# Selected keys projected inside the loop over token tiles, fewer filler products at the norm, and 512-wide FFN sums in a decoder layer

**Profile.** How to read it: one execution, slowest core, us unless ns; L and a number is a source line. 1 busy time by engine, 2 the same in 40 slices (tenths; PEclk the granted TensorE clock), 3 DMA queues, 4 the chain that set the end, 5 groups by cost and what they waited for, 6 DMA issues and landing times.

```text
span 308.3 us, 4306 instructions; the slowest of 8 cores (304.9 to 308.3 us)
## 1 busy us (share of the span) xinstructions
PE 293.3 (95%) x1556; PEld 243.1 (79%) x1556; DVE 249.0 (81%) x373; ACT 211.4 (69%) x329; POOL 43.9 (14%) x55
## 2 busy tenths in 40 slices
PE   7999986999999999999999999999999999999991
PEld 3688866999998887688877786658788888888880
DVE  2478689995986879999997992977989889889486
ACT  3564595375777598989799962616979779779430
POOL 4003000024011510893362000000000000000000
PEclk9999997899999999999999999999999999999998
DMA  7999997024794069404848999999999999996001
GB/s 158 304 326 335 251 308 270 0 68 118 272 287 143 0 205 334 147 0 138 248 160 223 294 345 328 343 334 346 344 334 316 319 337 344 335 327 247 0 0 68
DMA packets 14949, 71.37 MB, mean 231 GB/s; under 512 B 1424, under 2 KB 1696, under 8 KB 8528
## 3 DMA queue, kind: packets, MB, share of 16 engines
q1 hardware_dynamic: 14624, 70.36, 70.0%
q0 software_dynamic: 304, 0.74, 0.9%
HBM read 70.57 MB, written 0.52 MB: 231 GB/s over the span
## 4 chain that ended last, share of the span: by engine, by line
PE 76%; DVE 13%; DMA 4%; ACT 3%; issue 2%; POOL 1%; DVEq 0%; SPq 0%; ACTq 0%
PE ps L1251 50%; PE ps L1299 7%; PE ps L1586 4%; DVE w_lo L956 4%; PE ps L1452 3%; PE ps L1439 3%; DMA w_raw<-w_q 2%; PE ps L1424 2%; ACT w_hi L725 2%; DVE pt_lo L1098 2%; DVE cx_raw L992 2%; DVE p_wc L1082 2%; PE ps L1617 1%; DMA x_raw<-x_t 1%; PE ps L1648 1%
## 5 line engine op out<-in xcount | busy, mean ns | idle before, releaser
L956 DVE TENSOR_TENSOR w_lo<-w_raw,w_hi 128x1024 fp32r<-128x1024 f32 (+3 forms) x122 | 134.3, 1147 | 21.2 <-ACT w_hi L725 20.4
L725 ACT ACTIVATE w_hi<-w_raw 128x1024 fp32r<-128x1024 f32 (+3 forms) x122 | 113.1, 983 | 12.4 <-DMA w_raw<-w_q 7.0
L1251 PE MATMUL ps<-w_hi,turned_hi 128*128 128x512 f32 x64 | 25.9, 405 | 0.7 <-DVE turned_lo L1204 0.7
L1251 PE MATMUL ps<-w_hi,turned_lo 128*128 128x512 f32 x64 | 25.1, 392 | 0.0
L1251 PE MATMUL ps<-w_lo,turned_hi 128*128 128x512 f32 x64 | 25.0, 391 | 0.0
L1098 DVE TENSOR_TENSOR pt_lo<-ps,pt_hi 128x512 fp32r<-128x512 f32 (+1 forms) x32 | 21.2, 684 | 2.7 <-ACT pt_hi L825 2.6
L1251 PE MATMUL ps<-w_hi,u_hi 128*128 128x256 f32 (+1 forms) x96 | 21.7, 321 | 0.5 <-DVE u_lo L1222 0.5
L1251 PE MATMUL ps<-w_lo,u_hi 128*128 128x256 f32 (+1 forms) x96 | 21.5, 319 | 0.0
L1251 PE MATMUL ps<-w_hi,u_lo 128*128 128x256 f32 (+1 forms) x96 | 21.5, 318 | 0.0
L1251 PE MATMUL ps<-xh,w_hi 128*128 128x320 f32 (+3 forms) x48 | 16.1, 362 | 3.7 <-DVE w_lo L956 3.7
L825 ACT ACTIVATE pt_hi<-ps 128x512 fp32r<-128x512 f32 (+1 forms) x32 | 18.1, 596 | 1.8 <-PE ps L1439 1.6
(11 more groups left out here) (191 smaller groups left out, 646.9 us busy)
## 6 DMA issues: line engine op xcount, KB each, us to landing
w_raw<-w_up SPq DMA_DIRECT2D x16, 1024.0 KB, 18.5
w_raw<-w_down SPq DMA_DIRECT2D x16, 1024.0 KB, 19.7
w_raw<-w_gate SPq DMA_DIRECT2D x8, 1024.0 KB, 7.0
w_raw<-w_q SPq DMA_DIRECT2D x4, 1024.0 KB, 9.4
w_raw<-w_cmp_w SPq DMA_DIRECT2D x4, 1024.0 KB, 8.2
w_raw<-w_branch SPq DMA_DIRECT2D x4, 1024.0 KB, 6.1
w_raw<-w_out SPq DMA_DIRECT2D x4, 1024.0 KB, 14.7
x_raw<-x_t SPq DMA_DIRECT2D x7, 512.0 KB, 12.1
```

What stands on the lines that cost most here:

```text
L725: act.activation(hi_of(n)[:, tiles], unit(w_raw, RAW_SLOT, n)[:, tiles], ACT.Copy).then_inc(w_hi_ready, 1)
L956: dve.tensor_tensor(lo_of(n)[:, tiles], unit(w_raw, RAW_SLOT, n)[:, tiles], hi_of(n)[:, tiles], ALU.subtract).then_inc(w_lo_ready, 1)
L1251: done = pe.matmul(to, stat, moving[columns], start=first and n == 0, stop=last and n == 2)
```

**Old kernel.**

| | us |
|---|---|
| median of 2 runs | 309.81 (309.61 to 310.01) |
| profiled execution | 310.15, span of its slowest core 308.3 |
| TensorE busy (share of span) | 293.3 (95%) |
| TensorE weight loads | 243.1 (79%) |
| VectorE busy | 249.0 (81%) |
| ScalarE busy | 211.4 (69%) |
| GpSimd busy | 43.9 (14%) |
| DMA | 71.37 MB, mean 231 GB/s |

**Task.**

```python
def hybrid_mixer(u, w_in, ...):
    q_a, kc, vc, ks, vs, kw, vw, g_a, q_b, k_b, v_b, gate_a, gate_b = jnp.split(u @ w_in, split_offsets(), axis=-1)
    o_a = nsa_attention(...)     # kc, vc: compressed, ks, vs: selected, kw, vw: window of 512; 8 heads, 2 kv heads, 64 wide
    o_b = banded_attention(...)  # q_b, k_b, v_b: window of 128, with sinks
    merged = jax.nn.sigmoid(gate_a) * (o_a @ w_branch_a) + jax.nn.sigmoid(gate_b) * (o_b @ w_branch_b)
    return merged @ w_out

mix = hybrid_mixer(h, ...)                                   # D_MODEL = SEQ = 1024
h = layer_norm(alpha * h + mix, ln1_g, ln1_b)
ff = jnp.square(jax.nn.relu(h @ w_up)) @ w_down              # D_FF = 4096
h = layer_norm(alpha * h + ff, ln2_g, ln2_b)
```

**Modification.**

1. The columns of kc, vc and ks stand together in five loads of their own (FIRST, one or two tiles each), with buffers of their own for raw, high and low parts. The loop over token tiles makes 18 products of 512 columns per tile, for three kinds, in place of 12. The idle products between its first parts are 4 and 2 instead of 6 and 6. The separate projection of the selected keys is gone; their high parts wait for the window keys.
2. The window keys are projected ahead of the hidden products and not behind them. Banks and the order of the splits on VectorE are set anew: the blocks of the compressed keys come ahead of the low parts of the last query unit and of the values.
3. At the first norm 2 filler products stand in place of 5. The first up products of a quarter start when its high rows are ready; the products with its low rows come last. VectorE makes the low parts of up2 behind the norm instead of before it.
4. The down products accumulate in two banks of 512 columns, where there were sums of 512, 256 and 256. The last chunk's products go to other banks, in the old three widths; VectorE adds the kept sums of the seven chunks before.

```diff
-UNITS = ([(f"kv{i}", 2, 2 * P) for i in range(KT // 2)] + [("kb", KT, P)]
...
-         + [(f"cmp_w1_{i}", CT // 2, CMP_HIDDEN) for i in range(4)] + [("kw", KT, P), ("ks", KT, P)]
+FIRST_COLS = (COL_KC, COL_VC, COL_KS)
+FIRST = [(0, 1), (1, 2), (2, 4), (4, 6), (6, 8)]
+FIRST_OF = [i for i, (k0, k1) in enumerate(FIRST) for _ in range(k0, k1)]
+UNITS = ([("kb", KT, P)]
+         + [(f"q{i}", KT // 2, HALF) for i in range(4)] + [(f"v{i}", KT // 2, VALUE_COLS) for i in range(2)] + [("kw", KT, P)]
+         + [(f"cmp_w1_{i}", CT // 2, CMP_HIDDEN) for i in range(4)]
...
-        return {"project_kw": lambda: {"piece": HIDDEN_PIECES, **split(U["kw"], 1)},
-                "project_ks": lambda: {"project_kw": 1, **split(U["ks"], 1)},
+        return {"project_kw": lambda: {},
...
-                "ks_high": lambda: {"project_ks": n // (2 * KV) + 1},
+                "ks_high": lambda: {"project_kw": 1},
...
-                "kw_high": lambda: {"project_kw": 1}, "kw_low": lambda: {"kw_high": 1},
+                "kw_high": lambda: {"piece": HIDDEN_PIECES}, "kw_low": lambda: {"kw_high": 1},
...
-                "piece": lambda: {"project_ks": 2 * (gate >= 0), **split(PIECE_UNITS[n // 4], n % 4 // 2),
+                "piece": lambda: {"project_kw": 1, **split(PIECE_UNITS[n // 4], n % 4 // 2),
...
@@ vector @@
-        for name in ("q0", "q1", "q2", "q3"):
+        for name in ("q0", "q1", "q2"):
             split(U[name])
-        dve.wait_ge(unit_done, U["kb"])
+        dve.wait_ge(first_done, 1)
         blocks(0)
+        keys_low("swa", KB_BANK)
+        split(U["q3"])
         split(U["v0"])
-        keys_low("swa", KB_BANK)
         split(U["v1"])
         blocks(1)
...
-        for name in ("up0", "up1", "up2"):
+        for name in ("up0", "up1"):
             split(U[name])
+
+        def keep_sums(half):
+            dve.wait_ge(unit_done, U[f"down{2 * FC - 3}"] + 1)
+            dve.scalar_tensor_tensor(out=final[:, HALVES[half]], in0=h[:, HALVES[half]], scalar=ALPHA,
+                                     in1=ps[:, FFN_BANK[half], :], op0=ALU.mult, op1=ALU.add).then_inc(sums_kept, 1)
...
         normed_low(len(QUARTERS) - 1)
-
+        split(U["up2"])
...
@@ tensor @@
         for part, (k, cols) in enumerate(X_PARTS):
...
+            for hi_w, hi_x in ((True, True), (False, True), (True, False)):
...
+                for kind, bank in enumerate((KC_BANK, VC_BANK, KS_BANK)):
+                    for c in edges:
+                        done = pe.matmul(ps[:, bank + c.start // HALF, :], (f_hi if hi_w else f_lo)[:, k, kind * P:(kind + 1) * P],
+                                         (xh if hi_x else xl)[:, k, c], start=k == 0 and hi_w and hi_x,
+                                         stop=k == KT - 1 and not hi_x)
             if part < 2:
-                stay_warm(6)
+                stay_warm(4 - 2 * part)
+        done.then_inc(first_done, 1)
...
-        for _ in range(5):
+        for _ in range(2):
             pe.matmul(ps[:, UP_BANK[1], :], turned[:, 0, :], turned[:, 0:HT, :].rearrange("p t q -> p (t q)"),
                       start=True, stop=True)
...
+                if j == 0:
+                    quarter, rest = divmod(k, QT)
+                    if rest == 0:
+
+                        if quarter + 1 < len(QUARTERS):
+                            turn_normed(quarter + 1)
+                        pe.wait_ge(ht_hi_ready, quarter + 1)
+                    for moving in (hi_of, lo_of):
+                        pe.matmul(ps[:, UP_BANK[0], :], turned_hi[:, k, :], moving(n)[:, t, :],
+                                  start=k == 0 and moving is hi_of, stop=False)
+                    if rest == QT - 1:
+                        pe.wait_ge(ht_lo_ready, quarter + 1)
+                        for back in range(rest, -1, -1):
+                            done = pe.matmul(ps[:, UP_BANK[0], :], turned_lo[:, k - back, :], hi_of(n)[:, t - back, :],
+                                             start=False, stop=k == KT - 1 and back == 0)
...
             for f in range(HT):
-                n, t = U[f"down{2 * j + f // 2}"], f % 2
-                done = wide_product(f, range(len(SUM_PARTS)), u_hi[j % 2], u_lo[j % 2], n, t, j == 0 and f == 0, False)
-                if t == 1:
+                for half, cols in enumerate(HALVES):
+                    done = down_product(ps[:, FFN_BANK[half], :], cols, j, f, j == 0 and f == 0, j == FC - 2 and f == HT - 1)
+                if f % 2 == 1:
                     done.then_inc(unit_done, 1)
```

More of the change, by code:

```diff
@@ L102 @@
 WINDOW_KEYS_AT, TURNS_AT = 147, 77
-RAW_RING = ([(3 + 8 * i, 0, LAST) for i in range(5)] + [(67, INPUT_READ + 6, LAST), (WINDOW_KEYS_AT, U["out0"], LAST)]
+RAW_RING = ([(3 + 8 * i, 0, LAST) for i in range(5)] + [(67, U["gate0"], LAST), (WINDOW_KEYS_AT, U["out0"], LAST)]
             + [(107, U["out1"], LAST), (115, U["out2"], LAST), (QUERIES_AT, U["out3"], LAST)]
@@ L182, in attention_order @@
     keys = [sum(n for _, _, n, _ in u["row"]) for u, _ in PARTS]
-    work = {"project_kw": [6.4], "project_ks": [5.2] * 2,
+    work = {"project_kw": [7.1],
             "scores": [0.08 * (len(u["row"]) - 1) + 2 * (n + 64 * (len(u["row"]) - 1)) / 2400 for (u, _), n in zip(PARTS, keys)], "maxima": [0.1 * len(u["row"]) + n / 960 for (u, _), n in zip(PARTS, keys)],
@@ L228, in needs @@
             first_slc = u["number"] == KV
[L229 to L230 removed]
+            return {"scores": {"maxima": n - 1, "piece": HIDDEN_PIECES, "ks_low": 4 * KV if first_slc else 0,
+                               "kw_low": n >= KV * R, "cmp_low": u["kind"] == "wc"},
                     "maxima": {"scores": n + 1, "turn": TURNED_BEFORE[u["number"]]},
@@ L281, with layer @@
 ORDER = attention_order()
-def layer(nc, x_t, x_own, key_token, query_token, weights, cmp_w2, cmp_pos, sinks, ln, out):
+def layer(nc, x_t, x_own, key_token, query_token, first_weights, weights, cmp_w2, cmp_pos, sinks, ln, out):
     ctx = ExitStack()
@@ L310, in layer @@
     warm = sb("warm", 1.625, [P, 1])
-    idle = sb("idle", 184, [P, HALF], mybir.dt.bfloat16)
+    idle = sb("idle", 159, [P, HALF], mybir.dt.bfloat16)
     t_swa = sb("t_swa", 1.6875, [P, SWA_KEYS])
@@ L408, in layer @@
     SUM_BANK = (6, 7, 1)
+    FFN_BANK, LAST_BANK = (6, 7), (0, 1, 4)
     w_loaded = [sem(f"w_loaded{i}") for i in range(len(RAW_RING))]
+    f_loaded = [sem(f"f_loaded{i}") for i in range(len(FIRST))]
+    f_hi_ready = sem("f_hi_ready")
+    f_lo_ready = sem("f_lo_ready")
+    first_done = sem("first_done")
     w_hi_ready = sem("w_hi_ready")
@@ L507, in sum_part, with last_part @@
         return ps[:, SUM_BANK[i], 0:SUM_PARTS[i].stop - SUM_PARTS[i].start]
+    def last_part(i):
+        return ps[:, LAST_BANK[i], 0:SUM_PARTS[i].stop - SUM_PARTS[i].start]
     def unit(buffers, slots, n):
@@ L622, in _ @@
         for part, (k, cols) in enumerate(X_PARTS):
-            if part == 0 or (k % 2 == 0 and k > 0):
-                load_unit(U["kv0"] + k // 2)
+            k0, k1 = FIRST[FIRST_OF[k]]
+            if k == k0 and cols.start == 0:
+                sp.dma_start(f_raw[:, k0:k1, :], first_weights[FIRST_OF[k]]).then_inc(f_loaded[FIRST_OF[k]], 16)
             sp.dma_start(x_raw[:, k, cols], x_t[k][:, cols]).then_inc(x_loaded[part], 16)
@@ L757, in _ @@
         for part, (k, cols) in enumerate(X_PARTS):
-            if part == 0 or (k % 2 == 0 and k > 0):
-                split(U["kv0"] + k // 2)
+            k0, k1 = FIRST[FIRST_OF[k]]
+            if k == k0 and cols.start == 0:
+                act.wait_ge(f_loaded[FIRST_OF[k]], 16)
+                act.activation(f_hi[:, k0:k1, :], f_raw[:, k0:k1, :], ACT.Copy).then_inc(f_hi_ready, 1)
             act.wait_ge(x_loaded[part], 16)
@@ L772, in _ @@
         blocks_high(0)
-        split(U["cmp_w1_0"])
+        split(U["kw"])
         act.wait_ge(vt_done, 1)
@@ L861, in _ @@
                 half, copy = divmod(n, 2 * KV)
[L862 to L865, removed]
+                act.wait_ge(unit_done, INPUT_READ + 1)
+                act.wait_ge(own_copied, 2)
                 keys_high("slc", KS_BANK + half, [copy], half)
             elif kind == "kw_high":
-                act.wait_ge(unit_done, U["kw"] + 1)
+                act.wait_ge(unit_done, U["cmp_w1_3"] + 1)
                 keys_high("win", KW_BANK)
@@ L894, in _ @@
                            ps[:, MT_BANK + half, :].rearrange("p (t q) -> p t q", t=HT), ACT.Copy).then_inc(mt_ready, 1)
-        for name in ("up0", "up1", "up2"):
-            split(U[name])
+            split(U[f"up{half}"])
+        split(U["up2"])
         def deviation(n):
@@ L1003, in _ @@
         for part, (k, cols) in enumerate(X_PARTS):
-            if part == 0 or (k % 2 == 0 and k > 0):
-                split(U["kv0"] + k // 2)
+            k0, k1 = FIRST[FIRST_OF[k]]
+            if k == k0 and cols.start == 0:
+                dve.wait_ge(f_hi_ready, FIRST_OF[k] + 1)
+                dve.tensor_tensor(f_lo[:, k0:k1, :], f_raw[:, k0:k1, :], f_hi[:, k0:k1, :],
```

(64 more changed lines are left out.)

61 lines of the change are left out of this document (26 added, 35 removed).

**Outcome.** The kernel now needs 3.1% more time.

The changed kernel took 319.54 us (median of 11 runs) against 309.94 (10 runs): ratio 1.031, 95% interval 1.029 to 1.034, so it is 3.1% slower. Some executions of every kernel here ran several per cent longer, at a lower granted clock on some cores, and the ratios and their intervals are of the others. The profiled execution took 319.92 us, the span of its slowest core 318.1.

The account below looks back on a forecast made before the run. It took TensorE, with VectorE close behind, to bound the kernel where the change acts. Its terms: 309.8 - 6.0 (attention) - 0.4 (norm) - 1.0 (FFN) = 302.4 us; likeliest 302.6 us, range 299.4 to 307.0.

Parts of the forecast that it names:

- 10.9 us are missing behind the values, so 8.3 to 8.6 us are saved on TensorE, of which 6 arrive: Behind value projection: moved key products shorten TensorE's work by 8.3 to 8.6 us; later window scores leave 6 us.
- The loop's price: Loop over token tiles: selected keys delay the queries about 9.5 us; values start about 6.4 us later, end 2.6 later.
- The idling and the low clock: Around 39 to 64 us: TensorE's 3.7 us of idling and 3.5 us of low clock should go.
- The window keys ahead of the hidden products: Attention: sliding-window scores start some 9.5 us later, pushing VectorE's softmax work against its busy 130 to 147 us.
- VectorE as the limit behind late scores: Rival, attention: VectorE limits it and it ends where it did; about 308.5 us; within 2% given 0.40.
- The other half of that rival: Ahead of the first down product: a wait of TensorE lowers its clock; part of the same 308.5 us rival.
- The norm: First norm: three fillers of 0.86 us go, third up unit's low parts delay the first down product; 0.4 us net gain.
- The FFN: FFN: a chunk goes from 11.11 us for 60 products to 10.98 for 48; seven chunks save 1.0 us.

**Why the prediction was wrong.**

It forecast 302.6 us (its terms add up to 302.4) and a gain, and the kernel took 319.5. The main cause of the loss is that the change moved 10.9 us of products, the projection of the selected keys, from a place in the attention where they cost no time into the loop over token tiles, a stretch in which TensorE hardly waits. There they end the values 5.4 us later (median of the eight cores), and nothing comes back behind. Most of the rest, 4.3 us, arises in the attention, with the window keys ahead of the hidden products and the order of work that this brought.

1. **"10.9 us are missing behind the values, so 8.3 to 8.6 us are saved on TensorE, of which 6 arrive": this step failed, and it is the one that decides.** The forecast took TensorE's gapless rows in the attention (21.5 us busy of 21.5 from 86.5 to 108 us) for a limit. With 42 of the 48 products of the selected keys left out where they stood, 9.6 us of work, the kernel of before took 310.3 us against 309.4 (ratio 1.0035, 1.001 to 1.006). TensorE was idle in their place, and from the values to the merged rows the eight cores took 110.7 to 111.8 us, where they took 110.8 to 110.9 with the products. The products had covered TensorE's waits for the other engines, whose work sets the length of this stretch. The Trainium skill, "Trainium Kernel Development and Optimization", Best Practices, has the distance from the roofline judged by the flops utilisation and the busy share of weight loads, and not by matmul busy time. This trace agrees that matmul busy time misled; the share of weight loads would have misled here as well, at 19.25 of those 21.5 us.

2. **The loop's price: too small.** The forecast was that the loop would end 9.5 us later, since 6 of the products stand where idle products stood, and the values 2.6 us later, since idling of 3.7 us and a low clock worth 3.5 us would go. On the slowest cores the loop ended 11.0 us later: the 42 further products of its dense part took 9.7 us, as reckoned, but that part began at 13.3 us and not at 12.0, behind a wait of 2.0 us for a tile of x. The idling and the low clock did go (TensorE is gapless from 13.3 us to the end of the window keys, at full clock), and 7.0 us came back, for which the forecast had 6.9. So the values ended 4.0 us later. They also began 4.0 us later, not 6.4: their projection took the same time in both kernels, as the low clock had been ahead of it. The forecast had read the low clock from the slowest core, and only two of the eight had it: between loop and values the mean granted clock was 0.92 on cores 5 and 7 and 1.00 on the six others. The median core got back 4.4 us of 9.9, and its values ended 5.4 us later.

3. **The window keys ahead of the hidden products: forecast to delay the scores by 9.5 us, they delayed them by 17.2.** 4.0 us are the later values and 7.0 the window keys themselves, 11.0 in all. The other 6.2 hold the waits of an order that the forecast did not look at: the buffer for the high parts of the third hidden unit comes free when the window keys end, at 85.7 us, which is also when the selected keys may be copied, and both ScalarE and VectorE took the copies first.

The copies and the split behind them on VectorE, from the changed kernel's timeline (start, us, engine, line, what, count, idle before):

```profile
88.22 5.73 DVE L982 TENSOR_TENSOR k_slc<-ps,k_slc 64x512 fp32r<-64x512 f32 x8 [3.33 <-ACT k_slc L750]
93.98 6.91 DVE L974 TENSOR_TENSOR w_lo<-w_raw,w_hi 128x1024 fp32r<-128x1024 f32 x6
```

TensorE waited 3.9 us for that split, and 48 products of 256 columns then took 8.32 us at a mean granted clock of 0.68; 72 such products took 8.87 us before. With the copies put behind the split, which gave ScalarE and VectorE most of their later work in another order too, the kernel took 315.7 us against 319.5. The hidden products still ended at 102.0 us against 103.7, so most of the 6.2 us was still there; no run took it away with the window keys in front.

4. **VectorE as the limit behind late scores.** This was named as the strongest way to miss, with 308.5 us, and is in part what happened. From the hidden products to the merged rows the kernel before took 99.1 us and the changed one 90.3, so of the 17.2 us of delay only 8.8 came back. The other half of that rival was seen too: TensorE waited 1.8 us ahead of the first down product, and the granted clock was 0.83 behind the wait. The named time was too low since it had the attention end where it did; it ended 8.4 us later. That VectorE is the limit is not shown. It was busy for 81.94 of the 90.3 us and ScalarE for 75.35, and the chain of waits runs through ScalarE from 118 to 135 us and through TensorE for most of the time from 140 to 184 us.

5. **The norm.** A gain of 0.4 us was forecast, and where the up weights arrive in time it is 0.6: from the merged rows to the first down product the kernel with the copies behind the split takes 34.0 us on all eight cores, the kernel before 34.6 on all eight. The changed kernel gets this gain on four of its cores (34.0 or 34.1 us) and takes 35.1 to 35.9 us on the others; the forecast had left the weights' arrival out. VectorE splits its fifth gate unit from 152.4 us on, where it began at 135.0 before; the loads of up weights wait for the buffers of gate units, and the first lands at 202.4 us on the slowest core, 8.4 us behind the first half of the merged rows; before it landed at 186.9, 1.3 us behind. With the norm part put back as it was, the rest changed, the changed kernel was shorter by 1.4 us behind the merged rows (114.6 against 116.0, medians), but its slowest core was late from the loop on, and its ratio was 1.038 (1.034 to 1.043) against 1.031. What the norm part does to the changed kernel's time is open within a microsecond or two.

6. **The FFN.** 1.0 us was forecast (its own figures, seven times 11.11 less 10.98, give 0.9); alone it gave a ratio of 0.997 (0.994 to 1.000), 0.9 us, and 1.3 us in the trace. A chunk went from 11.11 to 10.91 us. In the changed kernel the whole FFN did not get shorter (81.6 us from the first down product to the last, against 81.4), because the first down products ran at a granted clock of 0.83 and took 10.09 us, where the same 36 took 8.46 to 8.50 us in the kernels that had full clock there. TensorE had waited 1.8 us ahead of them, but so it did in the kernel with the copies behind the split, which kept full clock, so that wait alone is not the reason.

**The account.** Medians of the eight cores of one execution each, in us; each column is a stretch:

| kernel | loop | to the values | to the merged rows | to the first down product | to the last FFN product |
|---|---|---|---|---|---|
| before | 31.5 | 40.8 | 110.9 | 34.6 | 81.3 |
| changed | 41.4 | 36.5 | 115.2 | 34.6 | 81.4 |
| copies of the selected keys behind the split, list re-sorted | 41.6 | 36.5 | 112.5 | 34.0 | 80.0 |
| window keys behind the hidden products, gate weights in their old slot | 41.7 | 36.5 | 111.6 | 34.8 | 81.4 |
| norm part put back | 41.7 | 36.5 | 115.2 | 34.6 | 80.0 |
| before, 42 products left out | 31.7 | 40.9 | 111.2 | 34.6 | 81.3 |
| before, 512-wide FFN sums | 32.2 | 40.2 | 110.9 | 34.6 | 80.0 |

The loop's products cost 5.4 us at the values, and this delay stays: with the window keys put back behind the hidden products the kernel took 316.1 us (ratio 1.022, 1.020 to 1.024). The attention adds 4.3 us; the window keys' place and the order of the list share them, and no kernel had both put right. Behind the merged rows the changed kernel, with its late up weights, takes 2.0 us more than the one with the copies behind the split (116.0 against 114.0), and that is what the norm and FFN parts would have gained. No kernel had the loop's part alone.

**What to carry to other kernels.**

Before work is moved out of a stretch because its engine looks full, leave that work out in place and measure: if the time stays, the work is cover for other engines' waits, and a place where its engine hardly waits is worse. When a fixed order of work on several engines is changed, look at which tasks are released by the same event, here the copies of keys and a split that TensorE waits for, and put the one that the limiting engine needs first. Compare the whole order before and after as well: one added need changed 109 of the 132 entries of VectorE's list, and the loads of up weights then began 9 us earlier. A buffer that is only free after a projection must not be given to the next unit that all engines queue for: that one slot cost 17 us, 333.0 us against 316.1.

**What the hardware showed that was not expected.**

Removing work lowered the clock of what was left. With the 42 products left out the granted clock was 0.86 from 86.5 to 108 us, where it had been 1.00, and TensorE's busy time in the kernel fell from 293.3 to 285.6 us, by 7.7 us where 9.6 us of work were taken out. Likewise in the changed kernel: TensorE was busy for 8.0 of the 10 us from 110 to 120 at a mean granted clock of 0.66 between the levels of 1.2 and 2.4 GHz, after 4.1 us of waiting for the gelu. The Trainium skill, "TensorE: Matmul & The Clock Gate", What's actually happening, says that the throttled state is the default and that activity lifts it; these rows agree.

Each product that wider sums saved was worth about 17 ns, at the same number of columns: 60 products took 11.11 us and 48 took 10.91, 0.20 us for 12 fewer. The Trainium skill, "TensorE: Matmul & The Clock Gate", "Wait — 56ns, not 53.3ns?", has a fixed cost of about 2.5 ns per matmul at the higher clock. In this kernel, where every product has a new stationary operand in fp32r, the trace has several times that; which of the two makes the difference was not run.
